# Exchanging the halves of queries and keys for rotary: permutation matmuls on TensorE, or transfers within SBUF

## The edit

The five products with a permutation go. ScalarE, after each copy out of PSUM, issues four transfers from SBUF to SBUF (two blocks of 64 partitions, two halves each) into a new tile `swapped`, which lies over `probs` and what follows it; in all 20 transfers. VectorE waits for 64 (four transfers of 16) on a semaphore of each tile and reads `swapped` instead of PSUM. The rows of the attention heads that aren't rotated are set to zero once by GpSimd, with the other fills. The two permutations leave `cst_a`, which shrinks from 290 to 34 columns. `alpha_ident` has a semaphore of its own, so that the wait for all fills no longer includes the load of `cst_b`. The wait for `rot_ak` ahead of rg0 goes, since bank 5 no longer holds an exchanged tile.

```diff
+        swapped = over("swapped", probs, [2 * WIN + WIN + (PAIRS + GROUP) * QW])
...
-            def project(u, dst, done, between=None):
+            def project(u, dst, done):
...
-            pe.wait_ge(cst_a_s, 16)
-            perm_r, perm_a = cst_a[:, A_PERM_R:A_PERM_A], cst_a[:, A_PERM_A:A_FREQ_R]
+            project("rq", bank(4), proj_rq)
+            project("aq0", bank(6), proj_aq)
             pe.wait_ge(raw_rk, 2)
-            mm(bank(3), perm_r, rk_raw[:, :, :].rearrange("p n t -> p (n t)"), start=True, stop=True)\
-                .then_inc(swap_rk, 1)
...
-            project("rq", bank(4), proj_rq, swap_k)
-            project("aq0", bank(6), proj_aq, swap_r)
-            project("aq1", bank(7), proj_aq, lambda: swap_q(0))
-            pe.wait_ge(rot_ak, 1)
-            project("rg0", bank(5), proj_rg, lambda: swap_q(1))
+            project("aq1", bank(7), proj_aq)
+            project("rg0", bank(5), proj_rg)
+            pe.wait_ge(raw_aq, 1)
             project("rg1", bank(6), proj_rg)
...
+            def swap(dst, src, done, half, heads):
+                for at in heads:
+                    for a, b in ((at, at + half), (at + half, at)):
+                        act.dma_start(dst[a:a + half, :], src[b:b + half, :]).then_inc(done, 16)
...
+            swap(rk_sw, rk_raw[:, :, :].rearrange("p n t -> p (n t)"), swap_rk, HALF_R, BLOCKS)
             copy(rk_hi, slots[SLOT["rk"]][:, :]).then_inc(rk_hi_s, 1)
...
             for j in range(2):
                 act.wait_ge(proj_aq, j + 1)
                 copy(aq_raw[:, 2 * j:2 * j + 2, :].rearrange("p n t -> p (n t)"), bank(6 + j)[:, 0:2 * QW])\
                     .then_inc(raw_aq, 1)
+                act.wait_ge(raw_aq, j + 1)
+                swap(aq_sw[j], aq_raw[:, 2 * j:2 * j + 2, :].rearrange("p n t -> p (n t)"), (swap_aq0, swap_aq1)[j],
+                     HALF_A, BLOCKS)
...
-            dve.wait_ge(swap_rk, 1)
-            a, b = rotate(rk_raw[:, :, :], bank(3), trig_r, slice(0, WIN), PAIRS)
+            dve.wait_ge(swap_rk, 64)
+            a, b = rotate(rk_raw[:, :, :], rk_sw, trig_r, slice(0, WIN), PAIRS)
...
-                dve.wait_ge(swap_aq, j + 1)
+                dve.wait_ge((swap_aq0, swap_aq1)[j], 64)
```

More of the change, by code:

```diff
@@ L43 @@
 PI_BELOW = 3.1415925
-A_PERM_R, A_PERM_A = 0, P
-A_FREQ_R, A_FREQ_A = 2 * P, 2 * P + 1
-A_FREQ_PRE = 2 * P + 2
+A_FREQ_R, A_FREQ_A, A_FREQ_PRE = 0, 1, 2
 A_END = A_FREQ_PRE + HALF_R
@@ L181, in build @@
         cos_k, sin_k = k_tables[:, 0, :, :, :], k_tables[:, 1, :, :, :]
+        swapped = over("swapped", probs, [2 * WIN + WIN + (PAIRS + GROUP) * QW])
+        rk_sw, ak_sw = swapped[:, 0:2 * WIN], swapped[:, 2 * WIN:3 * WIN]
+        rq_sw = swapped[:, 3 * WIN:3 * WIN + PAIRS * QW]
+        aq_sw = [swapped[:, 3 * WIN + (PAIRS + 2 * j) * QW:3 * WIN + (PAIRS + 2 * j + 2) * QW] for j in range(2)]
         place["end"], place["next"] = place["next"], first_half
@@ L239, in build @@
         out_s = sem("out")
-        filled = sem("filled")
+        filled, alpha_s = sem("filled"), sem("alpha")
         angle_s, sine_s = sem("angle"), sem("sine")
@@ L245, in build @@
         raw_rk, raw_ak, raw_rq, raw_aq = (sem("raw_" + n) for n in ("rk", "ak", "rq", "aq"))
-        swap_rk, swap_ak, swap_rq, swap_aq = (sem("swap_" + n) for n in ("rk", "ak", "rq", "aq"))
+        swap_rk, swap_ak, swap_rq, swap_aq0, swap_aq1 = (sem("swap_" + n) for n in ("rk", "ak", "rq", "aq0", "aq1"))
         rot_rk, rot_ak, rot_rq, rot_aq = (sem("rot_" + n) for n in ("rk", "ak", "rq", "aq"))
@@ L411, in project @@
                     last = columns(dst[:, n * QW:(n + 1) * QW], lambda k: w[:, k, n * P:(n + 1) * P], queries)
-                    if n == 0 and between is not None:
-                        between()
                 last.then_inc(done, 1)
-            pe.wait_ge(cst_a_s, 16)
-            perm_r, perm_a = cst_a[:, A_PERM_R:A_PERM_A], cst_a[:, A_PERM_A:A_FREQ_R]
+            project("rq", bank(4), proj_rq)
+            project("aq0", bank(6), proj_aq)
             pe.wait_ge(raw_rk, 2)
-            mm(bank(3), perm_r, rk_raw[:, :, :].rearrange("p n t -> p (n t)"), start=True, stop=True)\
-                .then_inc(swap_rk, 1)
[L422 to L435, removed]
-            project("rq", bank(4), proj_rq, swap_k)
-            project("aq0", bank(6), proj_aq, swap_r)
-            project("aq1", bank(7), proj_aq, lambda: swap_q(0))
-            pe.wait_ge(rot_ak, 1)
-            project("rg0", bank(5), proj_rg, lambda: swap_q(1))
+            project("aq1", bank(7), proj_aq)
+            project("rg0", bank(5), proj_rg)
+            pe.wait_ge(raw_aq, 1)
             project("rg1", bank(6), proj_rg)
@@ L704, in high @@
                     if f == 0:
+                        pe.wait_ge(alpha_s, 1)
                         for k in range(4 * half, 4 * half + 4):
@@ L786, in _ @@
             copy(newton[:, 0:P], ones_rms[:, :])
+            def swap(dst, src, done, half, heads):
+                for at in heads:
+                    for a, b in ((at, at + half), (at + half, at)):
+                        act.dma_start(dst[a:a + half, :], src[b:b + half, :]).then_inc(done, 16)
+            BLOCKS = (0, RET_QK)
             for n in range(PAIRS):
@@ L789, in _ @@
                 copy(rk_raw[:, n, :], bank((0, 7)[n])[:, 0:WIN]).then_inc(raw_rk, 1)
+            act.wait_ge(raw_rk, 2)
+            act.wait_ge(filled, FILLS)
+            swap(rk_sw, rk_raw[:, :, :].rearrange("p n t -> p (n t)"), swap_rk, HALF_R, BLOCKS)
             copy(rk_hi, slots[SLOT["rk"]][:, :]).then_inc(rk_hi_s, 1)
@@ L795, in _ @@
             copy(ak_raw[:, :], bank(1)[:, 0:WIN]).then_inc(raw_ak, 1)
+            act.wait_ge(raw_ak, 1)
+            swap(ak_sw, ak_raw[:, :], swap_ak, HALF_A, BLOCKS)
             act.wait_ge(proj_v, 1)
@@ L799, in _ @@
             copy(rq_raw[:, :, :].rearrange("p n t -> p (n t)"), bank(4)[:, 0:2 * QW]).then_inc(raw_rq, 1)
+            act.wait_ge(raw_rq, 1)
+            swap(rq_sw, rq_raw[:, :, :].rearrange("p n t -> p (n t)"), swap_rq, HALF_R, BLOCKS)
             for j in range(2):
@@ L1004, in _ @@
             dve.wait_ge(raw_rk, 2)
-            dve.wait_ge(swap_rk, 1)
-            a, b = rotate(rk_raw[:, :, :], bank(3), trig_r, slice(0, WIN), PAIRS)
+            dve.wait_ge(swap_rk, 64)
+            a, b = rotate(rk_raw[:, :, :], rk_sw, trig_r, slice(0, WIN), PAIRS)
             V.tensor_tensor(rkT[:, :, :], a, b, ALU.add).then_inc(rot_rk, 1)
             dve.wait_ge(raw_ak, 1)
-            dve.wait_ge(swap_ak, 1)
+            dve.wait_ge(swap_ak, 64)
             dve.wait_ge(filled, FILLS)
-            a, b = rotate(ak_raw[:, :].unsqueeze(1), bank(5)[:, 0:WIN], trig_a, slice(0, WIN), 1, (rot_rk, 1))
+            a, b = rotate(ak_raw[:, :].unsqueeze(1), ak_sw, trig_a, slice(0, WIN), 1, (rot_rk, 1))
             for g in range(KV_HEADS):
@@ L1026, in _ @@
             dve.wait_ge(raw_rq, 1)
-            dve.wait_ge(swap_rq, 1)
-            a, b = rotate(rq_raw[:, :, :], bank(0)[:, 0:2 * QW], trig_r, slice(Q0, WIN), PAIRS, (rot_ak, 1))
+            dve.wait_ge(swap_rq, 64)
+            a, b = rotate(rq_raw[:, :, :], rq_sw, trig_r, slice(Q0, WIN), PAIRS, (rot_ak, 1))
             own(V.tensor_tensor(rq_rot[:, :, :], a, b, ALU.add))
@@ L1036, in _ @@
                 dve.wait_ge(raw_aq, j + 1)
-                dve.wait_ge(swap_aq, j + 1)
-                a, b = rotate(aq_raw[:, 2 * j:2 * j + 2, :], bank((1, 4)[j])[:, 0:2 * QW], trig_a, slice(Q0, WIN), 2,
+                dve.wait_ge((swap_aq0, swap_aq1)[j], 64)
+                a, b = rotate(aq_raw[:, 2 * j:2 * j + 2, :], aq_sw[j], trig_a, slice(Q0, WIN), 2,
                               (rot_aq, 1) if j else None)
@@ L1312, in _ @@
             fills = [(ones_rms[:, :], 1.0 / RET_V), (akT[:, :, :], 0.0), (rqT[:, :, :, :], 0.0),
-                     (ones_ln[:, :], 1.0 / MODEL), (minus_half[:, :], -0.5),
+                     (swapped[:, :], 0.0), (ones_ln[:, :], 1.0 / MODEL), (minus_half[:, :], -0.5),
                      (eps_rms[:, :], RMS_EPS), (eps_ln[:, :], LN_EPS)]
@@ L1316, in _ @@
                 G.memset(dst, value).then_inc(filled, 1)
+            pool.wait_ge(filled, FILLS)
             pool.wait_ge(cst_b_s, 16)
-            G.tensor_scalar(alpha_ident[:, :], ident, ALPHA, None, ALU.mult).then_inc(filled, 1)
-            pool.wait_ge(filled, FILLS)
+            G.tensor_scalar(alpha_ident[:, :], ident, ALPHA, None, ALU.mult).then_inc(alpha_s, 1)
+            pool.wait_ge(alpha_s, 1)
             def split_lo(dst, src, hi):
@@ L1343, in constants @@
     d = np.arange(P) % RET_QK
[L1344 to L1347, removed]
     ret = 10000.0 ** -(np.arange(HALF_R, dtype=np.float32) * np.float32(1 / (HALF_R - 1))).astype(np.float64)
```

## The program it belongs to

```python
def rotary(t, pos, inv_freq, rot_dim):
    half = rot_dim // 2
    ang = pos.astype(jnp.float32)[:, :, None] * inv_freq
    cos, sin = jnp.cos(ang)[:, :, None, :], jnp.sin(ang)[:, :, None, :]
    t1, t2 = tf[..., :half], tf[..., half:rot_dim]
    out = jnp.concatenate([t1 * cos - t2 * sin, t2 * cos + t1 * sin, tf[..., rot_dim:]], axis=-1)
...
rq, rk, rv, rg, aq, ak, av = jnp.split(x @ w_in, IN_SPLITS, axis=-1)
y = concat(retention(rq, rk, rv, rg, pos), attention(aq, ak, av, sinks, pos)) @ w_out
h = layer_norm(ALPHA * x + y)
h = layer_norm(ALPHA * h + (gelu(conv(h @ w_up_a)) * conv(h @ w_up_b)) @ w_down)
return h + sigmoid(h @ w_gate) * (p @ w_ple)
```

## The kernel as it stood

| what | value |
|---|---|
| time of 3 runs, median | 287.95 us |
| time of the profiled execution | 287.51 us |
| its span on the slowest core, core 6 | 286.0 us |
| spans of cores 0 to 5, and of core 7 | 262.3 to 263.4 us, and 285.8 us |
| mean granted TensorE clock, cores 0 to 5, and cores 6 and 7 | 0.990 to 0.997, and 0.887 |
| granted clock of core 6, 25 to 128 us, 128 to 200 us, 200 to 250 us | 0.81, 0.86, 1.00 |
| PE busy on core 6, 25 to 54 us | 29.00 of 29.00 us |
| PE in the chain that ended last | 90% |
| DVE, ACT busy over the span | 59%, 36% |
| DMA share and rate on core 6, 25 to 54 us | 0.99, 333 GB/s |

### Profiler output for the unedited kernel

The page is one execution under the profiler, slowest core; times in us unless marked ns, Lnnn a source line. Parts: engine busy times, 40 slices in busy tenths (PEclk is TensorE's granted clock), DMA queues, the critical chain, the costliest instruction groups (busy, mean ns, idle before and its releaser), DMA issues.

```text
span 286.0 us, 5413 instructions; the slowest of 8 cores (262.3 to 286.0 us)
## 1 busy us (share of the span) xinstructions
PE 275.4 (96%) x1894; PEld 257.3 (90%) x1894; DVE 168.0 (59%) x354; ACT 103.3 (36%) x201; POOL 3.5 (1%) x15
## 2 busy tenths in 40 slices
PE   7599999999999999999999999999999999999894
PEld 6498999788999999999969999999999999998784
DVE  0389286487555453145355645687878776778523
ACT  2032015295511212031156334546455536643221
POOL 2000100000000000000000000000000000000000
PEclk9798888888888888888888888999999999999998
DMA  6999999910004930999992876899999999920002
GB/s 133 320 338 348 320 339 340 310 47 0 0 2 158 282 150 0 252 314 341 333 360 80 238 292 184 273 305 329 331 343 347 333 358 333 305 95 3 0 2 73
DMA packets 11546, 63.74 MB, mean 223 GB/s; under 512 B 1408, under 2 KB 2816, under 8 KB 4352
## 3 DMA queue, kind: packets, MB, share of 16 engines
q1 hardware_dynamic: 10512, 61.82, 65.6%
q10 hardware_dynamic: 1008, 1.57, 2.0%
HBM read 62.86 MB, written 0.52 MB: 222 GB/s over the span
## 4 chain that ended last, share of the span: by engine, by line
PE 90%; DVE 3%; DMA 3%; issue 1%; ACT 0%; SPq 0%; DVEq 0%; ACTq 0%
PE bank L693 27%; PE bank L359 7%; PE bank L608 6%; PE bank L365 6%; PE bank L352 5%; PE bank L354 4%; PE bank L353 4%; PE bank L702 3%; PE bank L714 3%; PE bank L703 3%; DMA slot<-lead 3%; PE bank L391 2%; PE bank L595 2%; PE bank L675 1%; PE bank L760 1%
## 5 line engine op out<-in xcount | busy, mean ns | idle before, releaser
L693 PEld LDWEIGHTS bank<-hT,slot 128*128 128x128 f32 x704 | 85.8, 198 | 2.2 <-issue 0.6
L693 PE MATMUL bank<-hT,slot 128*128 128x130 f32 x704 | 85.9, 283 | 0.0
L1239 DVE SCALAR_TENSOR_TENSOR conv_ab<-bank,conv,conv_ab 128x128 f32<-128x128 f32 x88 | 30.8, 350 | 26.4 <-ACT conv_ab L903 21.4
L903 ACT ACTIVATE conv_ab<-bank,conv 128x128 f32<-128x128 f32 x44 | 19.9, 453 | 19.9 <-PE bank L693 18.5
L948 DVE TENSOR_TENSOR down_lo<-slot,down_hi 128x1024 fp32r<-128x1024 f32 x22 | 26.8, 1216 | 0.0
L774 ACT ACTIVATE down_hi<-slot 128x1024 fp32r<-128x1024 f32 x22 | 23.1, 1049 | 5.3 <-DMA slot<-w_units 5.3
L359 PEld LDWEIGHTS bank<-slot,slot 128*128 128x128 f32 x160 | 22.2, 223 | 0.9 <-issue 0.6
L359 PE MATMUL bank<-slot,slot 128*128 128x130 f32 x160 | 22.2, 308 | 0.0
L948 DVE TENSOR_TENSOR part<-slot,part 128x512 fp32r<-128x512 f32 (+1 forms) x20 | 20.0, 1005 | 0.2 <-issue 0.2
L702 PE MATMUL bank<-down_hi,g_hi 128*128 128x512 f32 x44 | 19.5, 443 | 0.2 <-DVE g_hi L1255 0.2
L608 PE MATMUL bank<-mixT,slot 128*128 128x130 f32 x128 | 18.1, 309 | 0.0
(11 more groups left out here) (219 smaller groups left out, 413.1 us busy)
## 6 DMA issues: line engine op xcount, KB each, us to landing
slot<-w_units SPq DMA_DIRECT2D x49, 1024.0 KB, 11.7
slot<-x_units SPq DMA_DIRECT2D x6, 1024.0 KB, 27.3
slot<-lead SPq DMA_DIRECT2D x5, 256.0 KB, 10.8
gains<-ln SPq DMA_DIRECT2D x1, 1024.0 KB, 10.2
slot<-xw ACTq DMA_DIRECT2D x3, 256.0 KB, 8.1
slot<-lead ACTq DMA_DIRECT2D x2, 256.0 KB, 10.8
cst_b<-cst_b_in SPq DMA_DIRECT2D x1, 324.0 KB, 22.8
slot<-xw ACTq DMA_DIRECT2D x2, 128.0 KB, 3.4
```

The costliest lines, as they stand in the source:

```text
L693: last = mm(dst, w[:, part, k, :], hT[:, k, :], start=k == 0, stop=k == NK - 1)
L1239: last = V.scalar_tensor_tensor(out=c, in0=u, scalar=par[:, 2 - back:3 - back], in1=c, op0=ALU.mult, op1=ALU.add)
```

## Timing with the edit

Faster: a run takes 7.7% less time than it did.

| what | before | changed |
|---|---|---|
| first comparison, 6 launches each, median (range) | 288.42 us (287.85 to 288.87) | 276.34 us (265.64 to 287.20) |
| of these, launches with all eight cores at 0.98 or more of the clock | none, by their times | 265.64, 265.77, 266.98 us |
| of these, launches with two cores near 0.885 | all, by their times | 285.70, 285.86, 287.20 us |
| ratio as the comparison gives it | | 0.923, 95% interval 0.9169 to 0.9291 |

A forecast was written before the change was run, and what follows sets the result against it. TensorE was taken to bound the kernel where the change acts; removing 3.18 us of products, worth 2.7 to 3.2 us, likeliest 2.9 us, with the added transfers off the chain, gave 285.1 us, range 284.0 to 288.2 us.

The forecast's parts named there:

- the clock of the profiled core would hold: Core 6, 25 to 54 us: TensorE busy 29.00 of 29.00 us at a granted clock of 0.81, taken as the forecast's basis.
- the 2.9 us forecast: Whole kernel: likeliest gain from removing the five permutation products, within 2.7 to 3.2 us.
- forecast with 0.77: Whole kernel: chance of being faster by over 0.3%; within 0.3% had 0.08, slower by over 0.3% had 0.15.
- the removed products are 3.18 us on the chain: Five permutation products on TensorE, all on the chain that ended last: 3.18 us, worth 2.7 to 3.2 us.
- the lead is carried along: Behind the removed products TensorE stays busy almost without a wait to 254 us, keeping the lead, worth less from 200 us.
- the transfers land in 3 to 6 us: Last attention queries: issued by 40.6 us, landed by 47, rotated 2 us later; scores at about 50.9, leaving 2 us or more.
- The rival mechanism of the prediction: Transfers behind weight loads land some 15 us after issue, hold scores 7 us, time about 292 us; slower had chance 0.15.

## Looking back

### Why the prediction was wrong

**The main cause of the measured outcome** is TensorE's granted clock, not the work that was moved. The first comparison gave 276.34 us against 288.42 us and a ratio of 0.923, because three of six launches of the changed kernel kept the clock on all cores (265.64 to 266.98 us), while the six of the kernel before took 287.85 us and more, the time of a launch with two cores near 0.885 (287.51 us in the profiled one). The median of 276.34 us lies between the changed kernel's two kinds of launches, and none took it. On a chip where both kernels kept it, they took 265.83 and 265.9 us, ratio 1.0017 (0.9988 to 1.0047). On one where both lost it in every launch, they took 294.67 and 296.86 us. So the change is worth nothing that can be measured at full clock and 0.74% at the lower one, and the rest of the first difference comes with the launch: within the changed kernel alone, 265.6 to 267.0 us with the clock and 285.7 to 287.2 us without. Why the launches of the kernel before lost it in the first comparison, and half of the changed kernel's, stays open. The fall needs neither products nor transfers, since it came in all 11 launches of a kernel with no exchange; that the change makes it rarer isn't excluded.

**That the clock of the profiled core would hold** was taken for granted: the prediction read a granted clock of 0.81 off core 6 from 25 us on and forecast 285.1 us, with a range of 284.0 to 288.2 us, for launches of that kind. This is the step that failed. The three launches with two slow cores did take 285.70 to 287.20 us, inside the range, and their median of 285.86 us is 2.56 us under the kernel before, close to the 2.9 us forecast. The median of all six was 276.34 us. The sign was in the table of before: six cores of eight had spans of 262.3 to 263.4 us with the same work, so 264 to 266 us was a launch that could come up, and no chance was put on it. The kernel came out faster, as forecast with 0.77, but that it did so by 12 us has a cause that the prediction didn't name: so far it was luck. The Trainium skill (TensorE: Matmul & The Clock Gate, "Seeing it yourself", the note on the peak-current limiter) describes a peak-current limit that takes the whole die to 13/16 of the clock once three of its cores run dense products, and holds it while the load lasts. The level agrees with the 0.81 here. The extent and the hold don't in the first profile: there cores 6 and 7 fell together near 22 us while cores 4 and 5 stayed at 1.00, and core 6 was back at 1.00 from 200 to 250 us with products in all 50.00 us.

**That the removed products are 3.18 us on the chain, worth 2.7 to 3.2 us**, was nearly right for a core at the lower clock. With the exchange left out altogether the kernel took 2.65 us less, and with the products put back into the changed kernel 2.68 us more. On the chip where every launch was at the lower clock the changed kernel gained 2.19 us, 0.7 us less than the 2.9 us forecast: 0.25 us of that is the products' worth, put too high, and the rest may be a cost of the transfers, which the sum had at zero. It isn't shown at this clock, since the 0.46 us between the changed kernel and the one with no exchange lies inside their ranges.

**That the lead is carried along, since TensorE hardly waits**, holds only for the core it was read from. At the lower clock TensorE is late enough to find everything ready. At full clock TensorE comes to the same places earlier while VectorE, ScalarE and the loads keep their times: it waited 0.84 us for the rotated queries on core 0, then 0.17, 0.52 and 0.31 us for the softmax. The median lead over the cores at full clock shrank from 3.2 us at the first product of the retention values to 0.2 us at the retention scores; 2.6 us of the 3.2 us are the products. The softmax is held on VectorE by the split of a block of previous tokens, which is held by ScalarE's copy of a load.

**That the transfers land in 3 to 6 us and leave 2 us of slack.** Those of 32.5 and 64 KB took 6.7 to 9.8 us; of the 8 KB ones, which the estimate was for, the last on core 0 ended VectorE's wait 6.9 us after its issue. The issue cost was 0.64 us each, 2.6 us for four, and not 2 us. The estimate leaned on loads of 256 KB that ScalarE issued and that took 8.1 us, as if issued into 99% busy queues. They are the first loads of the kernel: issued from 1.1 to 3.0 us, when the queues of core 6 were 31% busy, and under way while these filled up (99% from 3 to 6 us). At the lower clock the transfers were in time all the same, with less slack: on the four cores at that clock the last queries were rotated 0.6 to 2.2 us before the scores began. The rival mechanism of the prediction, transfers behind weight loads that hold the scores, is what happened at full clock, at a tenth to a quarter of its size: on the eight cores of the changed kernel's first profile the scores waited 0.6 to 1.8 us for the rotated queries, not 7 us. The Trainium skill (DMA: Bandwidth & Descriptors, "Queues, rings and completion order") says that each engine takes turns between queues a packet at a time. That fits a queue of small transfers that got through 99% busy engines in about 7 us, while the loads of previous tokens, 1 MB each on SyncE's queue, landed 30.0 us after their issue (median in the changed kernel's profile); no run here shows the turns themselves.

**What cancels at full clock.** The kernel with both, products and transfers, took 267.1 us, 0.06 to 0.65% more than the kernel before with products alone (265.9 us): that is what the transfers cost there, with the small changes that came with them. Taking the products out again gives 265.83 us, 1.3 us less by the medians, with ranges that overlap. So a gain from the products of about the size of the transfers' cost would explain that nothing is left; the cost is shown, the gain is not clear of noise, and no kernel without any exchange ran at full clock.

### What to carry to other kernels

Look at the span and clock of every core before you forecast a time from the slowest one: if six cores of eight finish 23 us earlier with the same work, the forecast needs two cases, and two kernels may only be compared between launches of the same case. Work taken off a busy TensorE shows only as far as the next input that isn't ready yet, so read the slack of each later wait on the core with the fastest clock, where it is smallest. An exchange of partitions by transfer cost ScalarE 0.64 us for each issue and about 7 to 10 us of latency under queues that were 99% busy, and replaced products of 0.44 us each at full clock, one of 0.86 us.

### What the runs showed of the hardware

- The granted clock fell to 0.81, which is neither of TensorE's levels of 1.2 and 2.4 GHz but 13/16 of the upper one, on pairs of neighbouring cores together. In the first profile it did so near 22 us on cores 6 and 7, for about 160 us; in the four profiles of the chip where all launches were lower, near 18 to 21 us on cores 4 to 7, and in the changed kernel's profile there near 22 us on cores 2 and 3 and 28 us on cores 0 and 1. Before it fell TensorE had run products without a gap: core 6 of the first profile from 12 us on, cores 4 to 7 of the four others from 16 us on at the latest, in kernels with and without the exchange.
- The share of launches with such a fall differed by chip far more than by kernel: none of 12 and 1 of 23 on one chip, all of 8 and all of 11 on another, each time changed kernel and kernel before.
- Under queues 99% busy with weight loads, transfers within SBUF of 64 KB and 32.5 KB landed 7.5 and 7.0 us after their issue (medians of one core), and one of 8 KB ended the wait for it 6.9 us after its issue.
- The granted clock came back to 1.00 under load: core 6 of the first profile had 0.81 from 25 to 128 us and 1.00 from 200 to 250 us, with TensorE busy throughout both stretches.
